# Moving the differential heads' ratio of row sums to GpSimd in layer 0 of a two-layer encoder, with the splitting of queries and keys divided over three steps

## The chip, the cores and the metric

The kernel runs on 8 cores of one Trainium2 chip. The metric is the device time of the slowest core, in microseconds (us). Each core computes one tile of 128 output rows by itself; no data go between cores. TensorE (PE in the profile, PEld for its weight loads), VectorE (DVE), ScalarE (ACT), GpSimd (POOL) and SyncE (SP, which issues most transfers) each run their own instruction list in order and wait for one another by semaphores.

## The reference, cut to what matters

Two layers. In each, `h = RMSNorm(x)` is projected to queries, keys and values of two groups of heads; eight grouped-query heads and four differential heads attend; the result goes through an output projection, and a SwiGLU feed-forward follows. The change touches the differential heads:

```python
s1 = jnp.einsum('bqhd,bshd->bhqs', q1b, k1).astype(jnp.float32) * scale
s2 = jnp.einsum('bqhd,bshd->bhqs', q2b, k2).astype(jnp.float32) * scale
p = (jax.nn.softmax(s1, axis=-1) - lam * jax.nn.softmax(s2, axis=-1)).astype(v.dtype)
return jnp.einsum('bhqs,bshe->bqhe', p, v)
...
o_d = (rms_norm(o_d, diff_sub_norm, DIFF_NORM_EPS) * (1.0 - lambda_init)).reshape(B, S, DIFF_V)
```

Since the output of a differential head is normalised by its own root mean square, the kernel forms `exp(s1) - ratio * exp(s2)` with `ratio = lam * sum(exp(s1)) / sum(exp(s2))`, and a common factor drops out later.

## The kernel before, in words

A core holds 512 tokens in four tiles of 128, its own tile first. Layer 0 computes all four tiles (the keys and values of layer 1 need them), layer 1 only its own. Matrices are split into a high and a low part in fp32r so that three matmuls give nearly fp32 accuracy.

Attention in layer 0 is 32 **steps**: 8 pairs of heads by 4 tiles of queries. Steps 0 to 15 belong to grouped-query heads, steps 16 to 31 to the differential heads (pairs 4 to 7, one differential head each). The order is written out by hand for each engine in a function `attention_step`, and the engines run a software pipeline over it. For a differential step k the work is:

- TensorE: the two score products of step k (`scores`, into two of four banks; line 1477 of the trace), later a transposition of the combined probabilities (L1482), then the product with the values (L1490). The products of an output pair are transposed again (L1545) once four tiles are normalised.
- VectorE: the row maxima of step k (`row_max`, L1141), later `combine`: reciprocals of both row sums (`inverse_sums`, L1146), the ratio (L1154) and `prob0 = prob1 * ratio + prob0` over 512 columns (L1157); then the low part of the transposed probabilities (`probT_low`, L1162) and, once in four steps, `mixT_low` (L1173, L1175).
- ScalarE: two exponentials with their row sums (`exp`, L765), a squared sum used later as an epsilon (`eps_row`, L797), the high part of the transposed probabilities (L770), and the squares and copy of the output (`take_output`, L786 and L788).
- GpSimd: for each differential step `head_rms`: an addition (L560), a power of -0.5 (L562) and a scaling of the 128x128 output by it (L602); and for each pair `split_pair`, which makes the high parts of queries and keys (L579, L584, casts of 128x512) and the low parts (L586, L590, subtractions of 128x512).

The order within VectorE's list in the differential steps is: `row_max(e+2)`, `combine(e+1)`, sometimes `mixT_low(e)`, `probT_low(e)`. ScalarE's is `eps_row(e)`, high part of step e, the exponentials of step e+2, `take_output(e-1)`. TensorE's is `scores(e+2)`, transposition of step e (which waits for its combine), product of step e-1. `scores` of the first step of a pair waits for both low parts of that pair (`q_split`, `k_split`); every `scores(e)` waits for the exponentials of step e-2. GpSimd's list in turn e has, before, the whole of `split_pair(p+1)` in every fourth turn (when e+2 is a multiple of 4), then `head_rms(e-1)`.

After step 29 TensorE also computes pieces of the output projection (`out_half0`, L1385 to L1387) between the last steps. The output projection and the feed-forward follow, then layer 1, which has four differential steps of its own.

Of the kernel before, what the change touches and what calls it, by code (L numbers as in the profile page):

```python
# [15 lines left out]
F32 = mybir.dt.float32  # L16
# [3 lines left out]
ALU = mybir.AluOpType  # L20
# [4 lines left out]
P = 128  # L25
# [5 lines left out]
NQ = (T, 1)  # L31
# [5 lines left out]
PAIRS = 8  # L37
GQ = 4
COLS = 512
ROWS = 8  # L40
# [151 lines left out]
def steps(l):  # L192
    return PAIRS * NQ[l]
# [10 lines left out]
def k_index(p):  # L204

    return p // 2 if p < GQ else p - 2


def norm_event(l, m, t):

    return (0, T + NQ[0], 2 * T + NQ[0] + NQ[1])[l] + (T if m else 0) + t
# [5 lines left out]
def build(nc, x_seq, w_in, w_out, gqa_q_norm, gqa_k_norm, lam_vectors, sub_gains, gains, w_gate_up, w_down,  # L217
          ident_c, rope_c, laminit_c, y):
    ctx = ExitStack()
    with ctx:  # L220
        def sb(name, shape, dt=F32, where=ctx):
            return where.enter_context(nc.sbuf_tensor(name, shape, dt))
# [36 lines left out]
        lam_dif = sb("lam_dif", [P, L])  # L259
# [14 lines left out]
        neg_half = sb("neg_half", [P, 8])  # L274
        eps_col = sb("eps_col", [P, 8])
# [99 lines left out]
        inv_done = Signal("inv_done", steps(0))  # L375
        eps_row_done = Signal("eps_row_done", steps(0) // 2)
        ratio_done = Signal("ratio_done", steps(0) // 2)
# [170 lines left out]
        def _(pool):  # L548
            pool.memset(ones, 1.0).then_inc(pool_consts.sem, 1)
            pool.memset(neg_half[:, :], -0.5).then_inc(pool_consts.sem, 1)  # L550
            pool.memset(eps_col[:, :], EPS).then_inc(pool_consts.sem, 1)

# [16 lines left out]
            def split_pair(l, p):  # L569

                cols = slice(0, NQ[l] * P)
                b = p % 2
                if p < GQ:
                    pool.wait_ge(qkT_done.sem, qkT_done.at(l, ROTATED[l][G_Q, NQ[l] - 1]))
                else:
                    pool.wait_ge(qkT_done.sem, qkT_done.at(l, ROTATED[l][G_DK, T - 1]))
                if p >= 2:
                    pool.wait_ge(scores_done.sem, scores_done.at(l, (p - 1) * NQ[l] - 1))
                pool.tensor_copy(q_hi[:, b, cols], qkT[:, p, cols]).then_inc(q_hi_done.sem, 1)  # L579
                i = k_index(p)  # L580
                new = p >= GQ or p % 2 == 0
                kb = i % 2
                if new:
                    pool.tensor_copy(k_hi[:, kb, :], qkT[:, 8 + i, :]).then_inc(k_hi_done.sem, 1)  # L584
                pool.wait_ge(q_hi_done.sem, q_hi_done.at(l, p))
                pool.tensor_tensor(q_lo[:, b, cols], qkT[:, p, cols], q_hi[:, b, cols].bitcast(F32),  # L586
                                   ALU.subtract).then_inc(q_split.sem, 1)
                if new:
                    pool.wait_ge(k_hi_done.sem, k_hi_done.at(l, i))
                    pool.tensor_tensor(k_lo[:, kb, :], qkT[:, 8 + i, :], k_hi[:, kb, :].bitcast(F32),  # L590
                                       ALU.subtract).then_inc(k_split.sem, 1)

# [17 lines left out]
            pool.wait_ge(pool_consts.sem, 3)  # L610
            for l in range(L):
# [15 lines left out]
                if l == 0:  # L627
                    split_pair(l, 0)
                    split_pair(l, 1)
# [316 lines left out]
        def _(dve):  # L946
# [201 lines left out]
            def combine(l, e):  # L1148
# [761 lines left out]
```

## Time and profile before

| | |
|---|---|
| median of 3 runs | 882.58 us (877.94 to 883.22) |
| span of the profiled execution, slowest core | 876.9 us |
| spans of the eight cores | 871.3 to 876.9 us |
| TensorE busy (matmul) | 834.5 us, 95% |
| VectorE busy | 534.7 us, 61% |
| ScalarE busy | 404.2 us, 46% |
| GpSimd busy | 141.3 us, 16% |
| largest shares of the chain that ended last | TensorE 71%, VectorE 19%, transfers 2%, ScalarE 2%, GpSimd 1% |

A row of the profile's timeline gives the start in us from the beginning of the span, the duration in us, engine, line and operation, then output and inputs by the program's names with the shape; in brackets stands how long the engine had been idle, and what it waited for. The chain of waits is followed back from the last instruction; a piece in it counts only the part of an instruction that lies on the chain. TensorE's busy share is an average over stages with different limits; the change lies between 183 and 243 us, in the differential steps of layer 0.

### The profile page before, as it was taken

The page shows a single profiled execution, that of the slowest core. Times are in us where ns is not written, and L with a number is a line of the kernel's source. Part 1 is how long each engine was busy: PE and PEld are TensorE (multiplying, and loading weights), DVE is VectorE, ACT ScalarE, POOL GpSimd, SP SyncE. Part 2 cuts the span into 40 slices and gives each one's busy share as a digit, 9 for nine tenths or more (in the row PEclk, how much of TensorE's full clock was granted, in tenths as well). Part 3 has the DMA queues.
Part 4 walks back from the last instruction along what each step waited for, and adds up shares of the span by engine and source line. Part 5 has one row for each costly group of instructions (what it writes and reads, how often), then busy time and mean ns, then how long its engine had stood idle before and what let it go on. Part 6 is the DMA issues. An engine that isn't in the chain of part 4 may idle for free.

```text
span 876.9 us, 12586 instructions; the slowest of 8 cores (871.3 to 876.9 us)
## 1 busy us (share of the span) xinstructions
PE 834.5 (95%) x5046; PEld 686.5 (78%) x5046; DVE 534.7 (61%) x735; ACT 404.2 (46%) x714; POOL 141.3 (16%) x173
## 2 busy tenths in 40 slices
PE   5899999998999999999999999999999998799996
PEld 4788877866788888888888888888888776578775
DVE  5657469899754543343343343343278599689994
ACT  5443329888633522222213213223155548688772
POOL 2132002137411000000000000000011000635551
PEclk9999999999999999999999999999999999999998
DMA  8833220000032733323323323323026506799970
GB/s 203 250 97 100 92 93 6 3 1 2 1 99 69 192 97 96 96 73 120 97 73 120 96 73 120 96 74 118 25 73 195 190 2 205 250 292 334 312 239 24
DMA packets 85580, 102.99 MB, mean 117 GB/s; under 512 B 3473, under 2 KB 53009, under 8 KB 85522
## 3 DMA queue, kind: packets, MB, share of 16 engines
q1 hardware_dynamic: 84944, 100.09, 36.9%
q0 software_dynamic: 576, 2.10, 0.8%
q8 instruction: 40, 0.66, 0.3%
q14 instruction: 18, 0.15, 0.1%
q10 hardware_dynamic: 2, 0.00, 0.0%
HBM read 101.65 MB, written 0.52 MB: 117 GB/s over the span
## 4 chain that ended last, share of the span: by engine, by line
PE 71%; DVE 19%; DMA 2%; ACT 2%; issue 2%; SPq 1%; POOL 1%; DVEq 0%; POOLq 0%; ACTq 0%
PE bank L1385 12%; PE bank L1387 12%; PE bank L1386 12%; PE bank L1634 9%; PE bank L1636 9%; PE bank L1635 9%; DVE w_lo L951 9%; PE bank L1490 3%; DVE neg_max L1141 3%; DMA w_raw<-in_w_in 2%; DVE probT L1162 2%; PE bank L1482 2%; DVE stage L1157 1%; PE bank L1477 1%; PE bank L1429 1%
## 5 line engine op out<-in xcount | busy, mean ns | idle before, releaser
L669 ACT ACTIVATE w_hi<-w_raw 128x1024 fp32r<-128x1024 f32 x161 | 168.4, 1058 | 308.3 <-PE bank L1636 149.9
L951 DVE TENSOR_TENSOR w_lo<-w_raw,w_hi 128x1024 fp32r<-128x1024 f32 x149 | 202.8, 1378 | 160.9 <-ACT w_hi L669 160.2
L1385 PE MATMUL bank<-w_hi,hT 128*128 128x512 f32 (+1 forms) x448 | 172.3, 385 | 2.8 <-ACT stage L744 2.4
L1387 PE MATMUL bank<-w_hi,hT 128*128 128x512 f32 (+1 forms) x448 | 168.3, 376 | 0.0
L1386 PE MATMUL bank<-w_lo,hT 128*128 128x512 f32 (+1 forms) x448 | 168.1, 375 | 0.0
L1634 PE MATMUL bank<-hT,w_hi 128*128 128x512 f32 (+1 forms) x368 | 140.0, 381 | 0.1
L1635 PE MATMUL bank<-hT,w_hi 128*128 128x512 f32 (+1 forms) x368 | 139.8, 380 | 0.0
L1636 PE MATMUL bank<-hT,w_lo 128*128 128x512 f32 (+1 forms) x368 | 139.8, 380 | 0.0
L1385 PEld LDWEIGHTS bank<-w_hi,hT 128*128 128x128 f32 x448 | 86.4, 193 | 19.0 <-ACT stage L744 2.8
L1387 PEld LDWEIGHTS bank<-w_hi,hT 128*128 128x128 f32 x448 | 85.9, 192 | 15.2
L1386 PEld LDWEIGHTS bank<-w_lo,hT 128*128 128x128 f32 x448 | 86.6, 193 | 13.8
L1385 PE MATMUL bank<-w_hi,actT_hi 128*128 128x512 f32 x220 | 85.9, 391 | 0.2 <-DVE actT_lo L1243 0.2
L1387 PE MATMUL bank<-w_hi,actT_lo 128*128 128x512 f32 x220 | 85.6, 389 | 0.0
L1386 PE MATMUL bank<-w_lo,actT_hi 128*128 128x512 f32 x220 | 85.6, 389 | 0.0
L1634 PEld LDWEIGHTS bank<-hT,w_hi 128*128 128x128 f32 x368 | 69.2, 188 | 13.3 <-DVE hT L997 0.4
L1635 PEld LDWEIGHTS bank<-hT,w_hi 128*128 128x128 f32 x368 | 69.2, 188 | 13.2
L1636 PEld LDWEIGHTS bank<-hT,w_lo 128*128 128x128 f32 x368 | 69.2, 188 | 13.1
L560 POOL TENSOR_TENSOR ms<-ss,eps_col 128x1 f32<-128x1 f32 x13 | 2.7, 204 | 411.8 <-ACT junk L686 411.8
L1490 PEld LDWEIGHTS bank<-v,probT 128*128 128x128 f16 x1200 | 51.1, 99 | 15.3 <-issue 6.9
L1490 PE MATMUL bank<-v,probT 128*128 128x64 bf16 (+1 forms) x1200 | 56.7, 203 | 4.7 <-DVE probT L1162 3.8
L1256 DVE TENSOR_TENSOR x<-x,bank 128x512 f32<-128x512 f32 x48 | 32.7, 685 | 44.7 <-PE bank L1387 44.7
L765 ACT ACTIVATE stage<-bank,neg_max 128x512 f32<-128x512 f32 x80 | 54.3, 688 | 8.5 <-DVE neg_max L1141 8.4
(122 smaller groups left out, 1029.0 us busy)
## 6 DMA issues: line engine op xcount, KB each, us to landing
w_raw<-in_w_gate_up SPq DMA_DIRECT2D x75, 512.0 KB, 4.8
w_raw<-in_w_down SPq DMA_DIRECT2D x37, 512.0 KB, 4.8
w_raw<-in_w_in SPq DMA_DIRECT2D x36, 512.0 KB, 4.5
w_raw<-in_w_out SPq DMA_DIRECT2D x13, 512.0 KB, 3.8
stage<-in_w_gate_up SPq DMA_DIRECT2D x7, 512.0 KB, 7.0
x<-in_w_gate_up SPq DMA_DIRECT2D x6, 512.0 KB, 7.0
x<-in_w_down SPq DMA_DIRECT2D x6, 512.0 KB, 9.4
x<-in_x_seq SPq DMA_DIRECT2D x4, 512.0 KB, 8.2
```

What stands on the lines that cost most here:

```text
L669: act.activation(w_hi[SPLIT_SLOT[n]][:, :], w_raw[RAW_SLOT[n]], ACT.Copy).then_inc(w_hi_done.sem, 1)
L765: act.activation(prob[:, b, h, :], bank[:, 2 * b + h, :], ACT.Exp, bias=neg_max[:, b, h:h + 1], accum_out=row_sum[:, e % ROWS, h:h + 1]).t ...
L951: dve.tensor_tensor(w_lo[s][:, :], w_raw[RAW_SLOT[n]], w_hi[s][:, :].bitcast(F32), ALU.subtract).then_inc(w_lo_done[0].sem, 1)
L1141: dve.tensor_reduce(neg_max[:, b, :], bank[:, 2 * b:2 * b + 2, :], AX.X, ALU.max, negate=True).then_inc(max_done.sem, 1)
L1256: dve.tensor_tensor(xs, xs, bank[:, down_bank(g, c, t), :], ALU.add).then_inc(down_added.sem, 1)
L1385: pe.matmul(out, a_hi, b_hi, start=first, stop=False)
L1386: pe.matmul(out, a_hi, b_lo, start=False, stop=False)
L1387: return pe.matmul(out, a_lo, b_hi, start=False, stop=last)
L1490: last = pe.matmul(out, probT[:, b, a, k, :], v[i][:, k, vcol:vcol + width], start=(k, a, i) == terms[0], stop=(k, a, i) == terms[-1])
L1634: pe.matmul(o, hi[:, k, :], a_hi, start=k == 0, stop=False)
L1635: pe.matmul(o, hi[:, k, :], a_lo, start=False, stop=False)
L1636: last = pe.matmul(o, lo[:, k, :], a_hi, start=False, stop=k == KT - 1)
```

## The change

Two things move. First, in layer 0 VectorE no longer forms the ratio. GpSimd does, in a new function `sums_ratio(e)`: the row sum of the second exponential to the power -1, then one `tensor_scalar` that multiplies by the first row sum and by lambda, both of them per-partition scalars. VectorE's `combine` waits for the semaphore of that result. Layer 1 keeps the old form. Second, `split_pair` becomes three functions. For pairs 5, 6 and 7 (turns e >= 14) they are placed in three successive turns, each behind `sums_ratio(e+2)` and ahead of `head_rms(e-1)`: high parts first, the queries' low part next, the keys' low part in the third. For the pairs before, all three stay in one turn.

```diff
-            def split_pair(l, p):
-
-                cols = slice(0, NQ[l] * P)
+            def split_pair_high(l, p):
+
                 b = p % 2
...
                 if p >= 2:
                     pool.wait_ge(scores_done.sem, scores_done.at(l, (p - 1) * NQ[l] - 1))
-                pool.tensor_copy(q_hi[:, b, cols], qkT[:, p, cols]).then_inc(q_hi_done.sem, 1)
-                i = k_index(p)
-                new = p >= GQ or p % 2 == 0
-                kb = i % 2
-                if new:
-                    pool.tensor_copy(k_hi[:, kb, :], qkT[:, 8 + i, :]).then_inc(k_hi_done.sem, 1)
+                pool.tensor_copy(q_hi[:, b, :], qkT[:, p, :]).then_inc(q_hi_done.sem, 1)
+                if new_keys(p):
+                    i = k_index(p)
+                    pool.tensor_copy(k_hi[:, i % 2, :], qkT[:, 8 + i, :]).then_inc(k_hi_done.sem, 1)
+
+            def split_pair_q_low(l, p):
+
+                b = p % 2
                 pool.wait_ge(q_hi_done.sem, q_hi_done.at(l, p))
-                pool.tensor_tensor(q_lo[:, b, cols], qkT[:, p, cols], q_hi[:, b, cols].bitcast(F32),
+                pool.tensor_tensor(q_lo[:, b, :], qkT[:, p, :], q_hi[:, b, :].bitcast(F32),
                                    ALU.subtract).then_inc(q_split.sem, 1)
-                if new:
+
+            def split_pair_k_low(l, p):
+
+                if new_keys(p):
+                    i = k_index(p)
                     pool.wait_ge(k_hi_done.sem, k_hi_done.at(l, i))
...
+            def sums_ratio(l, e):
+
+                c = e % ROWS
+                d = e - GQ * NQ[l]
+                pool.wait_ge(exp_done.sem, exp_done.at(l, 2 * e + 1))
+                pool.tensor_tensor(inv_sum[:, c, 1:2], row_sum[:, c, 1:2], neg_one[:, :],
+                                   ALU.pow).then_inc(share_done.sem, 1)
+                pool.wait_ge(share_done.sem, share_done.at(l, d))
+                pool.tensor_scalar(ratio[:, c:c + 1], inv_sum[:, c, 1:2], row_sum[:, c, 0:1], lam_dif[:, l:l + 1],
+                                   ALU.mult, ALU.mult).then_inc(ratio_done.sem, 1)
...
                 for e in range(-1, steps(l) + 1):
 
-                    if l == 0 and (e + 2) % nq == 0 and 2 <= (e + 2) // nq + 1 < PAIRS:
-                        split_pair(l, (e + 2) // nq + 1)
+                    if l == 0 and GQ * nq <= e + 2 < steps(l):
+                        sums_ratio(l, e + 2)
+                    p, turn = divmod(e + 2, nq)
+                    if l == 0 and 2 <= p + 1 < PAIRS:
+                        if turn == 0:
+                            split_pair_high(l, p + 1)
+                        if turn == (1 if e >= GQ * nq - 2 else 0):
+                            split_pair_q_low(l, p + 1)
+                        if turn == (2 if e >= GQ * nq - 2 else 0):
+                            split_pair_k_low(l, p + 1)
                     if e - 1 >= GQ * nq:
                         head_rms(l, e - 1)
...
-                inverse_sums(l, e)
-                dve.wait_ge(inv_done.sem, inv_done.at(l, e))
-                dve.scalar_tensor_tensor(ratio[:, c:c + 1], row_sum[:, c, 0:1], lam_dif[:, l:l + 1],
-                                         inv_sum[:, c, 1:2], ALU.mult, ALU.mult).then_inc(ratio_done.sem, 1)
+                if l:
+                    inverse_sums(l, e)
+                    dve.wait_ge(inv_done.sem, inv_done.at(l, e))
+                    dve.scalar_tensor_tensor(ratio[:, c:c + 1], row_sum[:, c, 0:1], lam_dif[:, l:l + 1],
+                                             inv_sum[:, c, 1:2], ALU.mult, ALU.mult).then_inc(ratio_done.sem, 1)
                 dve.wait_ge(ratio_done.sem, ratio_done.at(l, d))
```

A constant `neg_one` is set at the start, and a semaphore `share_done` lies between the two operations of the ratio.

VectorE's list around steps 16 and 17, before (`stage<-stage,ratio` is the combining over 512 columns, `neg_max` the row maxima):

```order
L1154 SCALAR_TENSOR_TENSOR ratio<-row_sum,lam_dif,inv_sum 128x1
L1157 SCALAR_TENSOR_TENSOR stage<-stage,ratio 128x512
L1162 SCALAR_TENSOR_TENSOR probT<-bank,map_scale,probT 128x512
L1141 TENSOR_REDUCE neg_max<-bank 128x2
L1146 RECIPROCAL inv_sum<-row_sum 128x2
L1154 SCALAR_TENSOR_TENSOR ratio<-row_sum,lam_dif,inv_sum 128x1
L1157 SCALAR_TENSOR_TENSOR stage<-stage,ratio 128x512
```

The same place after the change:

```order
L1192 SCALAR_TENSOR_TENSOR stage<-stage,ratio 128x512
L1197 SCALAR_TENSOR_TENSOR probT<-bank,map_scale,probT 128x512
L1175 TENSOR_REDUCE neg_max<-bank 128x2
L1192 SCALAR_TENSOR_TENSOR stage<-stage,ratio 128x512
```

The reciprocal and the ratio have left the list; five instructions of a step are now three.

GpSimd's list in turns 17 and 18, before (head norm of step 16, the whole splitting of pair 6, head norm of step 17):

```order
L560 TENSOR_TENSOR oms<-oss,eps_row 128x1
L562 TENSOR_TENSOR orstd<-oms,neg_half 128x1
L602 TENSOR_SCALAR mix<-mix,orstd 128x128
L579 CAST q_hi<-qkT 128x512
L584 CAST k_hi<-qkT 128x512
L586 TENSOR_TENSOR q_lo<-qkT,q_hi 128x512
L590 TENSOR_TENSOR k_lo<-qkT,k_hi 128x512
L560 TENSOR_TENSOR oms<-oss,eps_row 128x1
L562 TENSOR_TENSOR orstd<-oms,neg_half 128x1
L602 TENSOR_SCALAR mix<-mix,orstd 128x128
```

After the change, turn 18 and most of turn 19 (`inv_sum` and `ratio` are the new pair of operations):

```order
L611 TENSOR_TENSOR inv_sum<-row_sum,neg_one 128x1
L614 TENSOR_SCALAR ratio<-inv_sum,row_sum,lam_dif 128x1
L586 CAST q_hi<-qkT 128x512
L589 CAST k_hi<-qkT 128x512
L568 TENSOR_TENSOR oms<-oss,eps_row 128x1
L570 TENSOR_TENSOR orstd<-oms,neg_half 128x1
L626 TENSOR_SCALAR mix<-mix,orstd 128x128
L611 TENSOR_TENSOR inv_sum<-row_sum,neg_one 128x1
L614 TENSOR_SCALAR ratio<-inv_sum,row_sum,lam_dif 128x1
L595 TENSOR_TENSOR q_lo<-qkT,q_hi 128x512
```

Each ratio now stands in one queue with a piece of the splitting and a head norm, and the next ratio stands behind both.

## Rows read from the trace of the kernel before

**Rows 1.** Busy time by engine in layer 0's differential steps.

```profile
core 1: us, PE busy (x) PEld busy (x) DVE busy (x) ACT busy (x) POOL busy (x), PEclk, DMA share, GB/s
...
183.00:229.00 46.00, 40.85 (x462) 30.39 (x462) 44.64 (x79) 39.60 (x128) 23.86 (x41) 1.00 0.01 2
```

**Rows 2.** Chain of waits, differential steps: start us, us, engine, tile, line.

```profile
186.76 0.75 DVE stage L1157
...
199.25 0.75 DVE stage L1157
200.00 0.66 DVE probT L1162
200.66 1.13 DVE neg_max L1141
201.80 0.08 DVE inv_sum L1146
...
201.90 0.23 DVE ratio L1154
...
202.16 0.80 DVE stage L1157
...
208.02 0.75 DVE stage L1157
...
211.33 0.98 DVE ratio L1154
...
224.66 0.75 DVE stage L1157
```

**Rows 3.** Timeline of GpSimd (POOL), same stretch: start us, us.

```profile
193.63 0.19 POOL L560 TENSOR_TENSOR oms<-oss,eps_row 128x1 f32<-128x1 f32 x1 [12.18 <-ACT junk L786]
193.90 0.56 POOL L562 TENSOR_TENSOR orstd<-oms,neg_half 128x1 f32<-128x1 f32 x1
194.56 0.61 POOL L602 TENSOR_SCALAR mix<-mix,orstd 128x128 f32<-128x128 f32 x1
195.13 0.61 POOL L579 CAST q_hi<-qkT 128x512 fp32r<-128x512 f32 x1
...
196.27 1.70 POOL L586 TENSOR_TENSOR q_lo<-qkT,q_hi 128x512 fp32r<-128x512 f32 x1
197.93 1.27 POOL L590 TENSOR_TENSOR k_lo<-qkT,k_hi 128x512 fp32r<-128x512 f32 x1
199.16 0.19 POOL L560 TENSOR_TENSOR oms<-oss,eps_row 128x1 f32<-128x1 f32 x1
199.43 1.01 POOL L562 TENSOR_TENSOR orstd<-oms,neg_half 128x1 f32<-128x1 f32 x1
...
208.13 1.11 POOL L579 CAST q_hi<-qkT 128x512 fp32r<-128x512 f32 x1
...
211.01 1.27 POOL L590 TENSOR_TENSOR k_lo<-qkT,k_hi 128x512 fp32r<-128x512 f32 x1
...
224.44 0.61 POOL L602 TENSOR_SCALAR mix<-mix,orstd 128x128 f32<-128x128 f32 x1
```

**Rows 4.** Timeline of ScalarE: first exponential of three steps, one row-sum read.

```profile
198.67 0.69 ACT L765 ACTIVATE stage<-bank,neg_max 128x512 f32<-128x512 f32 x1 [0.39 <-DVE neg_max L1141]
...
199.92 0.20 ACT L765 ACTIVATION_READ_ACCUMULATOR stage<-bank,neg_max 128x1 f32 x1
...
201.83 0.69 ACT L765 ACTIVATE stage<-bank,neg_max 128x512 f32<-128x512 f32 x1 [0.39 <-DVE neg_max L1141]
...
204.78 0.69 ACT L765 ACTIVATE stage<-bank,neg_max 128x512 f32<-128x512 f32 x1 [0.32 <-DVE neg_max L1141]
```

**Rows 5.** Timeline of VectorE, last steps of the stretch.

```profile
227.57 0.75 DVE L1157 SCALAR_TENSOR_TENSOR stage<-stage,ratio 128x512 f32<-128x512 f32 x1
```

**Rows 6.** Timeline of TensorE, end of the stretch.

```profile
229.13 1.28 PE L1490 MATMUL bank<-v,probT 128*128 128x128 bf16 x20
230.22 0.48 PE L1385 MATMUL bank<-w_hi,hT 128*128 128x512 f32 x1
```

More of the change, by code:

```diff
@@ L206, in k_index, with new_keys @@
     return p // 2 if p < GQ else p - 2
+def new_keys(p):
+    return p >= GQ or p % 2 == 0
 def norm_event(l, m, t):
@@ L274, in build @@
         neg_half = sb("neg_half", [P, 8])
+        neg_one = sb("neg_one", [P, 1])
         eps_col = sb("eps_col", [P, 8])
@@ L374, in build @@
         exp_done = Signal("exp_done", 2 * steps(0))
-        inv_done = Signal("inv_done", steps(0))
+        inv_done = Signal("inv_done", steps(0) // 2)
         eps_row_done = Signal("eps_row_done", steps(0) // 2)
+        share_done = Signal("share_done", steps(0) // 2)
         ratio_done = Signal("ratio_done", steps(0) // 2)
@@ L551, in _ @@
             pool.memset(eps_col[:, :], EPS).then_inc(pool_consts.sem, 1)
+            pool.memset(neg_one[:, :], -1.0).then_inc(pool_consts.sem, 1)
             def load_gain(i):
@@ L578, in split_pair @@
                     pool.wait_ge(scores_done.sem, scores_done.at(l, (p - 1) * NQ[l] - 1))
[L579 to L584 removed]
+                pool.tensor_copy(q_hi[:, b, :], qkT[:, p, :]).then_inc(q_hi_done.sem, 1)
[4 more added lines that the diff above has]
+                b = p % 2
                 pool.wait_ge(q_hi_done.sem, q_hi_done.at(l, p))
[L586 removed]
+                pool.tensor_tensor(q_lo[:, b, :], qkT[:, p, :], q_hi[:, b, :].bitcast(F32),
                                    ALU.subtract).then_inc(q_split.sem, 1)
[L588 removed]
+            def split_pair_k_low(l, p):
+                if new_keys(p):
+                    i = k_index(p)
                     pool.wait_ge(k_hi_done.sem, k_hi_done.at(l, i))
[L590 removed]
+                    pool.tensor_tensor(k_lo[:, i % 2, :], qkT[:, 8 + i, :], k_hi[:, i % 2, :].bitcast(F32),
                                        ALU.subtract).then_inc(k_split.sem, 1)
+            def sums_ratio(l, e):
[7 more added lines that the diff above has]
+                                   ALU.mult, ALU.mult).then_inc(ratio_done.sem, 1)
             def head_rms(l, e):
@@ L608, in low @@
                                    ALU.subtract).then_inc(w_lo_done[1].sem, 1)
-            pool.wait_ge(pool_consts.sem, 3)
+            pool.wait_ge(pool_consts.sem, 4)
             for l in range(L):
@@ L627, in _ @@
                 if l == 0:
-                    split_pair(l, 0)
-                    split_pair(l, 1)
+                    for p in range(2):
+                        split_pair_high(l, p)
+                        split_pair_q_low(l, p)
+                        split_pair_k_low(l, p)
                 for e in range(-1, steps(l) + 1):
-                    if l == 0 and (e + 2) % nq == 0 and 2 <= (e + 2) // nq + 1 < PAIRS:
-                        split_pair(l, (e + 2) // nq + 1)
+                    if l == 0 and GQ * nq <= e + 2 < steps(l):
[8 more added lines that the diff above has]
+                            split_pair_k_low(l, p + 1)
                     if e - 1 >= GQ * nq:
```

## Prediction

> **What bounds the kernel now.** I read the shares of the engines first. TensorE is busy for 95% of the span, but that is a mean over stages, and the change lies in one of 46 us, the differential steps of layer 0. So the table of windows for that stretch comes next [rows 1]: VectorE is busy for 44.64 of 46.00 us, TensorE for 40.85, ScalarE for 39.60, GpSimd for 23.86, at a full granted clock. The limit here is VectorE. The chain of waits of the same stretch [rows 2] shows it: between two combines it runs on VectorE alone, 0.66 for the low part, 1.13 for the row maxima, then the reciprocal, the ratio and the next combine. From 199.25 to 202.16 a step takes 2.91 us. From the end of the maxima (201.80) to the combine (202.16) 0.36 us pass, and these go away with the change. VectorE's step would be 2.91 - 0.36 = 2.55.
>
> ScalarE would be next: from 201.83 to 204.78 it starts the same work 2.95 later, and 0.32 of that was waiting for the maxima [rows 4], so its own step is 2.63. That alone would be a gain of about 0.3 a step.
>
> **What the change adds on GpSimd.** It gets two instructions a step, on a queue that holds more than the window's 52% suggests, because each ratio must be ready at its combine.
>
> - The power is the operation of the head norm, with the same shape: from its start to the next instruction 194.56 - 193.90 = 0.66 [rows 3], waiting for its own semaphore included.
> - The scalar multiplication of 128x1 is in no row. From below it is bounded by the addition of 128x1, 0.19, from above by the same operation over 128 columns, 0.61 [rows 3]. I take the middle, 0.40, since the short form saves columns but has one scalar more. So a ratio R = 1.06, bounds 0.85 and 1.27.
> - A head norm H = 195.13 - 193.63 = 1.50 [rows 3].
> - The splitting of a pair: both casts 196.27 - 195.13 = 1.14, the queries' low part 1.23 to the next instruction when nothing disturbs it, the keys' 199.16 - 197.93 = 1.23 [rows 3]; together 3.60.
>
> Dividing the splitting over three turns removes nothing; it only keeps 3.60 from standing ahead of one ratio. Four steps of pairs 5 and 6 (combines 20 to 23 and 24 to 27) ask of GpSimd 4 x 1.06 + 4 x 1.50 + 3.60 = 13.84 us. Before, two such groups took 224.66 - 199.25 = 25.41 [rows 2], 12.7 each. GpSimd, not VectorE, would set the pace, and the ratio is the last thing that ends ahead of a combine.
>
> **Collisions.** An instruction of GpSimd that is taken up while VectorE combines (two SBUF inputs) waits until the combine ends. The power at 199.43 stands under the combine of 199.25 to 200.00 and takes 1.01 instead of 0.56; the cast at 208.13, under the combine from 208.02, takes 1.11 instead of 0.61; the queries' low part at 196.27 takes 1.70, 0.43 more than the 1.27 of its neighbour [rows 2, 3]. It works the other way too: the ratio on VectorE at 211.33, with GpSimd's subtraction from 211.01, takes 0.98 instead of 0.23 [rows 2, 3]. Today this happens about twice in four steps. After the change VectorE begins the combine at the moment the ratio is ready, which is when GpSimd takes its next instruction, so it should happen in each turn: mean (0.45 + 0.50 + 0.43) / 3 = 0.46, times four, 1.84. A group is then 15.68, and two 31.36.
>
> An instruction already under way is not stretched: the scaling at 224.44 and the combine at 224.66 keep 0.61 and 0.75 [rows 2, 3]. The Trainium skill (Advanced Engine Details and Errata, VectorE Performance Modes) says that GpSimd instructions and Vector instructions on both ports block each other, and (GPSIMD Engine Reference, Key points) counts those with two SBUF inputs in. Read to the letter, each turn would cost the whole 0.75 of a combine, 0.29 more than by the rows; that is a rival below.
>
> **The first and the last steps.** Combines 16 to 20 each come 0.36 earlier for VectorE, 1.8 in all, and there are no head norms yet in turns 14 to 16. Against it, both low parts of pair 5 now fall on combines 17 and 18; I charge each 0.75, the loss seen at 211.33. That leaves a gain of 0.3, with bounds from 1.8 (no collision) to a loss of 0.5 (scores of step 20 wait for the keys' low part, which ends later than today). From combine 28 to 29 the step was 227.57 - 224.66 = 2.91 [rows 2, 5]; now it is 1.06 + 1.50 + 0.46 = 3.02, a loss of 0.1. After combine 29 the product at 229.13 starts, and from 230.22 TensorE has matmuls of the output projection between the steps [rows 6], which cover what is late in steps 30 and 31. Combine 29 itself has no such cover, so its delay passes to the end.
>
> Costed at nothing: one more constant at the start (GpSimd then waits for sums); the unchanged splitting of pairs 0 to 4; layer 1, where the code is the same; the longer order of `mixT_low` and TensorE, which have the slack of a GpSimd-bound step (VectorE 2.55 against 3.02). Without that cover `mixT_low` would cost 0.66 once in four steps. Weights for the output projection are asked for long before, and no queue of transfers is passed.
>
> **The sum.** -0.3 + (31.36 - 25.41) + 0.1 = +5.8 us. The profiled execution's span of 876.9 becomes 882.7; the median of the runs shown is 5.7 above that span, so I forecast 882.58 + 5.8 = 888.4. With R at its bounds the nine turns give 1.9 either way: 886.5 to 890.3.
>
> **The rivals.**
>
> - *GpSimd keeps up (not slower).* Its turns drift against the combines and do not collide. A group then asks 13.84, or 13.0 with a ratio of 0.85. Two groups lose 2.3 or 0.6, the last step wins 0.35, the start 1.8. The time is 882.7 or 881.0. For it speaks that exponentials end at 200.12, two us before their neighbour's combine [rows 2, 4], so there is room for one ratio ahead of it; against it, that room is taken by the head norm before. It decides at 12.7 us of GpSimd work a group: below that, the change wins. Chance 0.25.
> - *The scalar multiplication is dear.* Two per-partition scalars at 1.0 instead of 0.40 put 0.6 on nine turns: 888.4 + 5.4 = 893.8. No row has that form; 0.61 with 128 columns and one scalar speaks against it. Chance 0.13.
> - *A full combine is lost in each turn.* GpSimd pays 0.75 rather than 0.46, nine times: 888.4 + 2.6 = 891.0. The rows at 199.43 and 208.13 speak against it, since both began early in a combine and lost 0.45 and 0.50. This is the rule quoted above. Chance 0.07.
> - *A gain of the whole amount.* 16 steps x 0.36 = 5.8 is all that leaves VectorE, so 876.8 is the floor; ScalarE's 2.63 keeps it from that. Chance 0.02.
>
> **How the numbers follow.** The forecast has 0.53. Measurements of this kernel can tell about 1%, 8.8 us, from no change. Faster by over 1% would need more than the floor gives: 0.01. Slower by over 1% is above 891.4: the dear multiplication and the half of the full exclusion that lies above it, with noise 0.18. The rest, 0.81, is within 1%. The range must reach to 881.0 on the side of the rival that keeps up; above, it takes in the dear multiplication with noise, 895. The likeliest case's own range is 886.5 to 890.3.
>
> **What would show it.** If right: in the stretch after 183 us GpSimd is busy for over 80%; combines in VectorE's list are preceded by idle time that ends with the ratio, 0.4 or more in a plain step and over 1 in steps with splitting; two groups take about 31 us; the power after a ratio takes about 1.0 rather than 0.56; ScalarE and TensorE wait longer, nothing else moves. If the power stays at 0.56 throughout, the collisions were wrong. If the multiplication shows 0.2 or 0.6 and more, R was. If VectorE has no idle time ahead of combines and the step is 2.6, the whole queue argument is wrong. A change outside 183 to 243 us would be one that I do not see.

## The result and the profile after

The changed kernel takes 883.93 us (median of 20 runs), the kernel before 881.88 us beside it on the same chip. The ratio is 1.0049, with a 95% interval of 1.0029 to 1.0070: 4.3 us more, 2.6 to 6.2. Forecast were 5.8 more, with a range from 881.0 to 895 us. In some executions of either kernel some cores run at a lower granted clock: the slowest of these are left out of every ratio, but not out of the two medians, and in the profiled one, where it was cores 0 and 1 (some 10 us longer than the others), I read core 3, whose span is 879.6 us (873.5 before).

```profile
span 889.8 us, 12587 instructions; the slowest of 8 cores (877.2 to 889.8 us)
PE 848.4 (95%) x5046; PEld 698.3 (78%) x5046; DVE 523.5 (59%) x703; ACT 405.1 (46%) x714; POOL 153.1 (17%) x206
...
PE 82%; DVE 7%; POOL 3%; DMA 2%; ACT 2%; issue 2%; SPq 1%; POOLq 0%; DVEq 0%; ACTq 0%
```

That is the page of the changed kernel. GpSimd is busy for 12 us more than before and VectorE for 11 less, and in the chain that ended last VectorE's share falls from 19% to 7%, while GpSimd's grows from 1% to 3% and TensorE's from 71% to 82%.

The table of windows of the changed kernel answers to [rows 1]:

```profile
core 3: us, PE busy (x) PEld busy (x) DVE busy (x) ACT busy (x) POOL busy (x), PEclk, DMA share, GB/s
183.00:229.00 46.00, 36.95 (x392) 28.27 (x389) 39.71 (x43) 33.72 (x108) 38.43 (x66) 0.93 0.01 1
202.00:206.00 4.00, 1.93 (x24) 1.55 (x24) 3.39 (x4) 2.49 (x9) 3.71 (x7) 1.00 0.00 0
216.00:220.00 4.00, 2.12 (x21) 1.48 (x18) 3.52 (x3) 2.04 (x9) 3.76 (x6) 0.91 0.01 2
220.00:225.00 5.00, 3.93 (x22) 2.91 (x21) 3.86 (x4) 2.17 (x9) 4.53 (x10) 0.50 0.00 0
```

GpSimd is busy for 38.43 of 46 us, 84%, where it was 23.86. VectorE, which had 1.4 us free, has 6. The clock column was not expected to change: TensorE's granted clock is 0.93 of full over the stretch and 0.50, the lower of its two levels, from 220 to 225. GpSimd's timeline answers to [rows 3]:

```profile
199.59 0.57 POOL L611 TENSOR_TENSOR inv_sum<-row_sum,neg_one 128x1 f32<-128x1 f32 x1
200.26 0.34 POOL L614 TENSOR_SCALAR ratio<-inv_sum,row_sum,lam_dif 128x1 f32<-128x1 f32 x1
200.56 1.27 POOL L595 TENSOR_TENSOR q_lo<-qkT,q_hi 128x512 fp32r<-128x512 f32 x1
201.78 0.64 POOL L568 TENSOR_TENSOR oms<-oss,eps_row 128x1 f32<-128x1 f32 x1
202.50 0.55 POOL L570 TENSOR_TENSOR orstd<-oms,neg_half 128x1 f32<-128x1 f32 x1
203.16 0.60 POOL L626 TENSOR_SCALAR mix<-mix,orstd 128x128 f32<-128x128 f32 x1
203.73 0.57 POOL L611 TENSOR_TENSOR inv_sum<-row_sum,neg_one 128x1 f32<-128x1 f32 x1
```

And VectorE's answers to [rows 2]:

```profile
200.64 1.74 DVE L1192 SCALAR_TENSOR_TENSOR stage<-stage,ratio 128x512 f32<-128x512 f32 x1 [1.20 <-POOL ratio L614]
...
204.78 1.73 DVE L1192 SCALAR_TENSOR_TENSOR stage<-stage,ratio 128x512 f32<-128x512 f32 x1 [0.61 <-POOL ratio L614]
...
208.92 0.75 DVE L1192 SCALAR_TENSOR_TENSOR stage<-stage,ratio 128x512 f32<-128x512 f32 x1 [0.61 <-POOL ratio L614]
...
223.54 1.23 DVE L1175 TENSOR_REDUCE neg_max<-bank 128x2 f32<-128x1024 f32 x1 [0.58 <-PE bank L1512]
```

Three of four combines now wait for GpSimd's ratio, 0.6 to 1.2 us. GpSimd takes up the next instruction of its list, a subtraction at 200.56, at the same moment, 0.08 ahead of the combine at 200.64, and the combine takes 1.74 instead of 0.75. In these turns GpSimd's own list runs without a pause: from 199.59 to the next power at 203.73 it is 4.14 us, where a step of VectorE took 2.91.

One measure serves for all that follows: the time from the end of the combine of step 16 to that of step 29. It is 40.8 us in the kernel before. The changed kernel's cores take 46.9 to 48.1, with a median of 47.8, so **this stage has lost 6.9 us**, more than the whole kernel has. The measure does not see what happens to combine 16 itself; where that matters it is given beside it.

### The profile page after: what moved, and what is told of

It is laid out like the page before. It is cut to its first block, busy times and chain, and to the rows that moved or that the text cites. A ratio compares the mean times of both kernels' runs of the same rounds, so it can differ in the third digit from the quotient of the medians.

```text
span 889.8 us, 12587 instructions; the slowest of 8 cores (877.2 to 889.8 us)
## 1 busy us (share of the span) xinstructions
PE 848.4 (95%) x5046; PEld 698.3 (78%) x5046; DVE 523.5 (59%) x703; ACT 405.1 (46%) x714; POOL 153.1 (17%) x206
## 4 chain that ended last, share of the span: by engine, by line
PE 82%; DVE 7%; POOL 3%; DMA 2%; ACT 2%; issue 2%; SPq 1%; POOLq 0%; DVEq 0%; ACTq 0%
PE bank L1420 15%; PE bank L1422 15%; PE bank L1421 15%; PE bank L1669 9%; PE bank L1671 9%; PE bank L1670 9%; PE bank L1525 4%; DMA w_raw<-in_w_in 2%; PE bank L1517 2%; PE bank L1512 2%; DVE neg_max L1175 1%; DVE w_lo L985 1%; DVE probT L1197 1%; PE bank L1447 1%; PE bank L1464 1%
## 5 line engine op out<-in xcount | busy, mean ns | idle before, releaser
L985 DVE TENSOR_TENSOR w_lo<-w_raw,w_hi 128x1024 fp32r<-128x1024 f32 x149 | 194.6, 1320 | 168.6 <-ACT w_hi L703 167.4
L1420 PE MATMUL bank<-w_hi,hT 128*128 128x512 f32 (+1 forms) x448 | 174.0, 388 | 2.1 <-POOL w_lo L631 1.0
L1422 PE MATMUL bank<-w_hi,hT 128*128 128x512 f32 (+1 forms) x448 | 170.3, 380 | 0.0
L1421 PE MATMUL bank<-w_lo,hT 128*128 128x512 f32 (+1 forms) x448 | 170.2, 380 | 0.0
L1420 PEld LDWEIGHTS bank<-w_hi,hT 128*128 128x128 f32 x448 | 88.0, 196 | 18.3 <-POOL w_lo L631 1.8
L1422 PEld LDWEIGHTS bank<-w_hi,hT 128*128 128x128 f32 x448 | 87.7, 196 | 15.1
L1420 PE MATMUL bank<-w_hi,actT_hi 128*128 128x512 f32 x220 | 88.5, 402 | 0.1
L1422 PE MATMUL bank<-w_hi,actT_lo 128*128 128x512 f32 x220 | 88.3, 401 | 0.0
L1421 PE MATMUL bank<-w_lo,actT_hi 128*128 128x512 f32 x220 | 88.2, 401 | 0.0
L1525 PEld LDWEIGHTS bank<-v,probT 128*128 128x128 f16 x1200 | 52.1, 99 | 14.2 <-issue 6.6
L1291 DVE TENSOR_TENSOR x<-x,bank 128x512 f32<-128x512 f32 x48 | 32.8, 686 | 46.1 <-PE bank L1422 46.0
```

Of the source, the lines that this page charges most:

```text
L985: dve.tensor_tensor(w_lo[s][:, :], w_raw[RAW_SLOT[n]], w_hi[s][:, :].bitcast(F32), ALU.subtract).then_inc(w_lo_done[0].sem, 1)
L1291: dve.tensor_tensor(xs, xs, bank[:, down_bank(g, c, t), :], ALU.add).then_inc(down_added.sem, 1)
L1420: pe.matmul(out, a_hi, b_hi, start=first, stop=False)
L1421: pe.matmul(out, a_hi, b_lo, start=False, stop=False)
L1422: return pe.matmul(out, a_lo, b_hi, start=False, stop=last)
L1525: last = pe.matmul(out, probT[:, b, a, k, :], v[i][:, k, vcol:vcol + width], start=(k, a, i) == terms[0], stop=(k, a, i) == terms[-1])
```

## The experiments

All ratios are to the kernel before. The columns are the ratio with its interval, the time from combine 16 to 29 with its range over the cores, and TensorE's granted clock over that stretch.

| kernel | ratio (95%) | 16 to 29, us | clock |
|---|---|---|---|
| before | 1 | 40.8 | 1.00 |
| changed | 1.0049 (1.0029 to 1.0070) | 46.9 to 48.1 | 0.86 to 0.93 |
| splitting not divided | 1.0058 (1.0044 to 1.0073) | 48.1 to 50.2 | 0.83 to 0.93 |
| splitting divided, ratio on VectorE | 0.9975 (0.9961 to 0.9988) | 41.3 | 1.00 |
| little splitting | 0.9937 (0.9922 to 0.9951) | 38.7 to 39.5 | 1.00 |
| power twice | 1.0109 (1.0096 to 1.0123) | 52.0 to 53.3 | 0.84 to 0.90 |
| TensorE kept busy | 0.9996 (0.9935 to 1.0058) | 46.1 | 1.00 |
| ratio on both engines | 1.0066 (1.0038 to 1.0094) | 45.6 to 48.6 | 0.89 to 0.96 |
| norm ahead of ratio | 1.0058 (1.0037 to 1.0079) | 46.3 to 47.9 | 0.86 to 0.96 |
| one norm a pair | 0.9949 (0.9892 to 1.0005) | 40.2, one core 41.8 | 1.00, one core 0.96 |
| the same again | 0.9984 (0.9968 to 0.9999) | 40.2 | 1.00 |
| constant alone | 0.9949 (0.9850 to 1.0049) | 40.8, two cores 41.3 | 1.00, two cores 0.82 |
| the same again | 0.9975 (0.9956 to 0.9994) | 40.8 | 1.00 |
| change, no new buffer | 1.0062 (0.9979 to 1.0145) | 46.4 to 47.8 | 0.86 to 0.96 |

**The two halves of the change apart.** First the ratio on GpSimd with the splitting in one turn:

```diff
-                        if turn == (1 if e >= GQ * nq - 2 else 0):
+                        if turn == 0:
                             split_pair_q_low(l, p + 1)
-                        if turn == (2 if e >= GQ * nq - 2 else 0):
+                        if turn == 0:
                             split_pair_k_low(l, p + 1)
```

> The changed kernel with the splitting of each pair in one turn again, behind the ratio; the ratio stays on GpSimd. Queue theory (GpSimd's work for four steps, 4 ratios + 4 head norms + one splitting, sets the pace): the work is the same, so combines 20 to 28 still take 31 to 33 us (25.4 before) and the time is 4 to 7 us above the kernel before (ratio 1.005 to 1.008); only the place of the waits changes, one long wait of VectorE of 3 to 4 us a group. Rival (dividing the splitting is what bounds the loss): 8 us or more above before.

Then the divided splitting with the ratio left on VectorE:

```diff
-                    if l == 0 and GQ * nq <= e + 2 < steps(l):
-                        sums_ratio(l, e + 2)
...
-                if l:
-                    inverse_sums(l, e)
+                inverse_sums(l, e)
...
```

> The splitting over three turns alone; VectorE forms the ratio as before. Queue theory: GpSimd has 9.6 us of work in a group that takes VectorE 12.7, so the time is within 1 us of before (ratio 0.998 to 1.002). Rival (the keys' low part comes later and holds up the scores of the next pair): combine 20 or 24 at least 1 us late and 2 to 4 us in all.

The ratio's move is the costly half. Both the time (1.0058) and combines 20 to 28 (31.2 to 33.4 us) came as the queue theory had them for the undivided kernel. There, one combine in four waits for the whole of the splitting, as VectorE's timeline of that kernel shows:

```profile
204.78 0.75 DVE L1192 SCALAR_TENSOR_TENSOR stage<-stage,ratio 128x512 f32<-128x512 f32 x1 [3.66 <-POOL ratio L614]
...
207.66 0.75 DVE L1192 SCALAR_TENSOR_TENSOR stage<-stage,ratio 128x512 f32<-128x512 f32 x1 [0.34 <-POOL ratio L614]
```

Dividing spreads 3.66 over three turns and saves 0.9 us of the stage in the median core (48.7, divided 47.8): 2.1 in steps 16 to 20, of which 1.4 are lost again from 20 to 28. The sum of GpSimd's work is what it was. Alone, dividing costs the stage 0.5. The rival had the scores of step 20 wait for the keys' low part, but VectorE has no wait there. What grows is its own ratio of step 20, which meets the low part of the queries in its new place:

```profile
196.01 1.28 POOL L595 TENSOR_TENSOR q_lo<-qkT,q_hi 128x512 fp32r<-128x512 f32 x1
196.09 1.23 DVE L1186 SCALAR_TENSOR_TENSOR ratio<-row_sum,lam_dif,inv_sum 128x1 f32<-128x1 f32 x1
```

In the kernel before the same instruction takes 0.47, so 0.76 are lost, and a part comes back later. Yet this second kernel is 2.2 us *faster* than the one before, just outside what I had expected (0.998 to 1.002). Nothing in the stage explains that; the constant, below, does.

**GpSimd's work made smaller, and larger.** The splitting of pairs 5 to 7 on 4 columns instead of 512:

```diff
+                n = 4 if p > GQ else TOK
-                pool.tensor_copy(q_hi[:, b, :], qkT[:, p, :]).then_inc(q_hi_done.sem, 1)
+                pool.tensor_copy(q_hi[:, b, 0:n], qkT[:, p, 0:n]).then_inc(q_hi_done.sem, 1)
...
```

> The changed kernel where the splitting of pairs 5, 6 and 7 covers 4 of 512 columns; the rest of it is left out, so those scores use parts of an older pair. Queue theory: 3.6 us a group fall to about 0.9, a turn is 0.97 + 1.50 + a collision of 0.46, a group 12.3 to 12.7; combines 20 to 28 take 24.5 to 25.5, the time is 1 us below to 1 above before. Rival (the two operations of the ratio alone cost it, by their latency behind the exponentials): combines 20 to 28 stay at 30 or more.

And a second power in every ratio:

```diff
+                pool.tensor_tensor(inv_sum[:, c, 0:1], row_sum[:, c, 1:2], neg_one[:, :], ALU.pow)
                 pool.tensor_tensor(inv_sum[:, c, 1:2], row_sum[:, c, 1:2], neg_one[:, :],
```

> The changed kernel with the power of each ratio done twice, 0.57 us more in each turn. Queue theory: each of some 12 turns that GpSimd bounds gets 0.57 longer, so 6 to 7 us above the changed kernel, 10 to 12 above before (ratio 1.012 to 1.014). Rival (GpSimd has slack between turns and collisions alone cost the time): at most 2 us above the changed kernel.

The stage follows GpSimd's work. With little splitting combines 20 to 28 take 25.4 us in the median core, as expected and as long as before the change: GpSimd's list of 10.4 us a group, collisions of 1.5 and a pause of 0.55 still make up 12.5. The 39 us of the whole stage are less than before because steps 16 to 20, with few head norms yet, take 10.7 instead of 12.5. The kernel is 5.5 us faster than before, where 1 either way was expected; the constant, below, has its part in that. With a second power in each turn, which adds 0.53, the stage grows by 4.7 us over the changed kernel in the median core, and the whole kernel by 5.3 (1.0109 against 1.0049), somewhat less than the 6 to 7 expected. A stage bound by VectorE would have hidden the power.

**One head norm a pair.** Less work of another kind: three instructions over four steps' data instead of twelve.

```diff
+            def pair_rms(l, p):
...
+                pool.tensor_tensor(oms[:, c], oss[:, c], eps_row[:, c], ALU.add).then_inc(oms_done.sem, T)
...
+                pool.tensor_tensor(orstd[:, c], oms[:, c], neg_half[:, 0:T], ALU.pow).then_inc(orstd_done.sem, T)
...
+                pool.tensor_tensor(mix[:, s:s + T, :], mix[:, s:s + T, :], spread(orstd[:, c], 2, P),
+                                   ALU.mult).then_inc(mix_diff.sem, T)
```

The norm of pairs 4 to 6 is formed this way; the last pair keeps a norm a step. The splitting is placed one turn later.

> The ratio stays on GpSimd, but the head norm of pairs 4 to 6 is done once a pair over four tiles (one addition, one power, one multiplication of 128x512: about 0.27 + 1.2 + 1.3 = 2.8 us instead of 6.0), and the splitting begins one turn earlier. Queue theory: a group asks 3.9 + 2.8 + 3.6 = 10.3 us of GpSimd, less than ScalarE's 11.1; only the turn with the norm comes late, by about 1 us; combines 20 to 28 take 23.5 to 25 and the time is 1 to 5 us below the kernel before. Rival (every ratio behind the exponentials costs the step its latency, whatever the queue): still 29 us or more for those eight steps.

> The kernel with one head norm a pair instead of one a step, once more, for a ratio with a narrow interval. Theory: GpSimd then has time for the ratio, the stage takes 40.2 us against 40.8 before and 47.8 after the change, and the constant's place gives 2 us: 2 to 3.5 us less than the kernel before, a ratio of 0.996 to 0.998, below 1 with its whole interval. Rival (the ratio's transfer to GpSimd cannot pay, since the longer norm is late for the output): 1.000 or more.

GpSimd's timeline in this kernel:

```profile
198.44 0.55 POOL L611 TENSOR_TENSOR inv_sum<-row_sum,neg_one 128x1 f32<-128x1 f32 x1 [1.27 <-ACT stage L819]
199.10 0.34 POOL L614 TENSOR_SCALAR ratio<-inv_sum,row_sum,lam_dif 128x1 f32<-128x1 f32 x1
199.40 0.20 POOL L635 TENSOR_TENSOR oms<-oss,eps_row 128x4 f32<-128x4 f32 x1
199.74 1.37 POOL L637 TENSOR_TENSOR orstd<-oms,neg_half 128x4 f32<-128x4 f32 x1
201.24 1.04 POOL L640 TENSOR_TENSOR mix<-mix,orstd 128x512 f32<-128x512 f32 x1
```

Four norms take 202.23 - 199.40 = 2.83 us here, 6.0 one by one. A group of four steps then asks 4 x 0.97 + 2.83 + 3.6 = 10.3 us of GpSimd, under the 12.7 that VectorE took, and GpSimd again waits for ScalarE ahead of a ratio (1.27). The stage takes 40.2 us on 15 of the 16 cores of both runs, 0.6 less than before the change. But combine 16, where the measure begins, now meets the queries' low part and takes 1.52: from the end of the row maxima ahead of it to its own end pass 2.36 us, 2.04 before. So moving the ratio pays 0.3 here, and not the 4 or 5 that 0.36 a step would be: the head norm of a pair stands ahead of one ratio in four (the combine at 203.25 waits 1.24), and one combine in four still meets a subtraction. Combines 20 to 28, for which 23.5 to 25 was expected, take 25.8, against 25.4 before. The kernel as a whole is 1.4 us faster than before (0.1 to 2.8), which is no more than the constant alone gives, so it does not show a gain of the ratio's move.

**Does the combine have to wait for the ratio?** In this kernel VectorE keeps both instructions, and GpSimd forms the same ratio once more, for nobody:

```diff
+            def shadow_ratio(l, e):
...
+                pool.wait_ge(exp_done.sem, exp_done.at(l, 2 * e + 1))
+                pool.tensor_tensor(shadow[:, c, 0:1], row_sum[:, c, 1:2], neg_one[:, :], ALU.pow).then_inc(share_done.sem, 1)
+                pool.wait_ge(share_done.sem, share_done.at(l, e - GQ * NQ[l]))
+                pool.tensor_scalar(shadow[:, c, 1:2], shadow[:, c, 0:1], row_sum[:, c, 0:1], lam_dif[:, l:l + 1],
+                                   ALU.mult, ALU.mult)
```

> The kernel before, with VectorE keeping its reciprocal and its ratio; GpSimd in addition forms the same ratio in a buffer that nobody reads, at the same places as after the change (power, wait for the exponentials' sum, scalar multiplication), with the constant at the place it has there. The splitting stays whole. Tells the load and the collisions on GpSimd from the wait for the ratio. Theory (a ratio awaited at each combine turns GpSimd's lateness into VectorE's): a group of four asks 4 x 0.97 + 4 x 1.4 + 3.6 = 13.1 us of GpSimd, above VectorE's 12.7, but only norms and splitting are awaited now, and those have slack of a step; from combine 16 to 29 it takes 41 to 44 us, not 47.8, and the granted clock stays at 1.00. Rival (what costs is the port: GpSimd's extra instructions slow VectorE's own): 46 us or more, and combines or row maxima that are longer than 0.75 and 1.13 in many steps. Time against the kernel before: -1 to +2 us by the theory (the constant's place gives about 2 back), +3 or more by the rival.

My expectation failed. The stage takes 45.6 to 48.6 us, as after the change, though no combine waits for GpSimd. The rival's time came, and its sign in part: most combines keep 0.75, but combines and ratios of the 13 steps together take VectorE 15.4 us in the median core against 14.2 before. So 1.2 of the 6.3 us lost are the port itself. TensorE's timeline shows where more of them go:

```profile
208.21 0.71 PE L1560 MATMUL bank<-ident,mix 128*128 128x128 f32 x4 [2.34 <-POOL mix L615]
208.71 1.06 PE L1497 MATMUL bank<-ident,stage 128*128 128x128 f32 x4
209.56 2.34 PE L1505 MATMUL bank<-v,probT 128*128 128x128 bf16 x20
```

and VectorE's what follows from it:

```profile
212.95 1.22 DVE L1156 TENSOR_REDUCE neg_max<-bank 128x2 f32<-128x1024 f32 x1 [1.67 <-PE bank L1492]
214.09 0.15 DVE L1161 RECIPROCAL inv_sum<-row_sum 128x2 f32<-128x2 f32 x1
214.28 1.02 DVE L1169 SCALAR_TENSOR_TENSOR ratio<-row_sum,lam_dif,inv_sum 128x1 f32<-128x1 f32 x1
215.34 1.72 DVE L1172 SCALAR_TENSOR_TENSOR stage<-stage,ratio 128x512 f32<-128x512 f32 x1
```

The last head norm of a pair is late by now, and TensorE, whose list has the transposition of the pair's output there, stands for 2.34 us with everything behind it: the next transposition, the product, the scores. The clock then falls (0.58 from 208 to 212; the product of 20 matmuls takes 2.34 instead of 1.28), the scores are late, the row maxima wait 1.67, and then both of VectorE's two-input instructions fall on the undivided subtractions (1.02 and 1.72). The load on GpSimd reaches the end here through the head norm, which it also feeds, and through the port. The combine's wait for the ratio is one way and not the only one. How the 6.3 us divide beyond the 1.2 was not measured.

**Order on GpSimd.** The head norm of a step moved ahead of the next ratio:

```diff
+                    if l == 0 and e - 2 >= GQ * nq:
+                        head_rms(l, e - 2)
                     if l == 0 and GQ * nq <= e + 2 < steps(l):
                         sums_ratio(l, e + 2)
...
-                    if e - 1 >= GQ * nq:
+                    if e - 1 >= GQ * nq and (l or e == steps(l)):
                         head_rms(l, e - 1)
```

> The changed kernel; in layer 0 GpSimd does the head norm of a step ahead of the next ratio's wait rather than behind the ratio and a piece of the splitting, so it can be done while the exponentials are still running. Theory (GpSimd is short of time altogether: it works without a pause in these turns): the order alone gives at most the pauses, which are 0.4 us in three or four turns; combine 16 to 29 takes 46 to 49 us, and the kernel stays 3 to 5 us over the one before. Rival (GpSimd has the time, and only the ratio's place behind norm and splitting hurts): 43 us or less, and no slower than the kernel before.

Nothing changes that the runs could tell, 46.3 to 47.9 and 1.0058. GpSimd has hardly a pause that another order could fill.

**The clock.** TensorE is given 6 further matmuls in three turns of four from step 20 to 27, into a bank that is free there, so that it works where it would wait:

```diff
+                if l == 0 and first_diff + 4 <= e < first_diff + 12 and e % 4 < 3:
...
+                    for _ in range(6):
+                        pe.matmul(bank[:, BANK_T + (e - 1) % 2, P:4 * P], v[0][:, 0, 0:P], v[0][:, 0, P:4 * P],
+                                  start=True, stop=True)
```

> The changed kernel with six more matmuls of 128x384 columns on TensorE in steps 20 to 22 and 24 to 26, into columns of the output banks that nothing reads, ahead of the wait for the combine. Clock theory (TensorE waits for late combines, its granted clock falls to 0.5 for a few us, and that adds to the loss): the clock stays at 1.00 in the stretch, combines 20 to 28 take 31.4 instead of 32.4 to 33.5, and 1 to 2 us come back. Rival (the clock lies off the path, GpSimd's queue alone sets the pace): the clock stays up and the stretch keeps its length within 0.3 us.

The granted clock is 1.00 and the stage takes 46.1 us on all eight cores, where the changed kernel's differ (median 47.8). So 1.7 of the 6.9 us are the clock. How it comes about shows in the changed kernel's timeline of TensorE:

```profile
214.25 1.28 PE L1525 MATMUL bank<-v,probT 128*128 128x128 bf16 x20
...
218.22 0.66 PE L1517 MATMUL bank<-ident,stage 128*128 128x128 f32 x4 [1.78 <-DVE stage L1192]
218.97 2.05 PE L1525 MATMUL bank<-v,probT 128*128 128x128 bf16 x20
221.85 0.80 PE L1512 MATMUL bank<-k_hi,q_hi 64*128 64x512 f32 x2 [0.83 <-issue]
```

It waits 1.78 for the late combine, having been busy for 2.12 us of the four from 216 to 220, and the next product takes 2.05 instead of 1.28 and the scores 0.80 instead of 0.50. They are then late themselves: the row maxima at 223.54 wait 0.58 for them. What lets the clock fall is shown only in part. On the same core TensorE had also waited 1.79 ahead of 202.43 and was busy for 1.93 of the four us from 202 to 206, and its clock stayed at 1.00. The whole kernel's ratio is too wide (0.9935 to 1.0058) to show 1.7 us; the stage's time shows it. The same run gives the queue's price by itself: steps 20 to 28 take 31.3 us, against 25.4 before (expected 31.4).

**The constant.** The kernel before, with the 4 bytes that the change needs, and nothing that uses them:

```diff
         neg_half = sb("neg_half", [P, 8])
+        neg_one = sb("neg_one", [P, 1])
         eps_col = sb("eps_col", [P, 8])
```

> The kernel before with the new tile of one column allotted where the change has it, and used by nothing: all tiles behind it in memory move, no instruction changes. In all four builds with the tile so far, the layer-0 feed-forward is 3.4 us longer and the layer-1 feed-forward 5 to 6 us shorter than before. Placement theory: both differences appear here, the differential steps are as before (40.8 us from combine 16 to 29), and the time is 2 us below before (ratio 0.997 to 0.999). Rival (they come from the instructions of GpSimd, by the length of its program): no difference to before.

> The kernel before with a constant of 4 bytes a partition that nothing uses, set out ahead of the buffers that follow it, once more, for a ratio with a narrow interval. Theory (the place of the buffers in SBUF changes both feed-forward stages, +3.4 us in layer 0 and -5.5 in layer 1): 2 us less than the kernel before, a ratio of 0.997 to 0.999, and 40.8 us from combine 16 to 29. Rival (the two changes of the stages came with the other edits or with disturbed runs): 1.000, and both stages as before.

And the whole change with the constant put into a buffer that was there already, so that no other moves:

```diff
+        neg_one = ms_half
...
-        neg_one = sb("neg_one", [P, 1])
```

> The changed kernel with the constant -1 kept in a tile that exists already, so that memory is laid out as before. Placement theory: the feed-forwards take what they took before, the differential steps keep the whole loss of 6 to 7 us, and the time is 6 to 7 us above before (ratio 1.0065 to 1.008) instead of 4.3. Rival: the same as the changed kernel, ratio 1.005.

Four bytes that nobody reads make the kernel 2.2 us faster (0.5 to 3.9). They come ahead of other buffers, and no instruction changes with them. Layer 0's feed-forward gets slower, by 3.4 us from its first gated product to layer 1's first row maxima (424.9 before, 428.3 with the constant, 424.9 in the changed kernel without it), and the stretch from there to the end faster, 155.4 us in the median core before, 149.5 with it, 155.4 in the changed kernel without it. The groups of lines show both, first the kernel before (TensorE from 330 to 700 us, VectorE from 735 to 875):

```profile
L1386 PE MATMUL bank<-w_lo,actT_hi 128*128 128x512 f32 x160 | 62.2, 389 | 0.0
...
L951 DVE TENSOR_TENSOR w_lo<-w_raw,w_hi 128x1024 fp32r<-128x1024 f32 x36 | 66.0, 1875 | 4.1 <-ACT w_hi L669 4.1
```

then the kernel with the constant alone:

```profile
L1387 PE MATMUL bank<-w_lo,actT_hi 128*128 128x512 f32 x160 | 62.9, 393 | 0.0
...
L952 DVE TENSOR_TENSOR w_lo<-w_raw,w_hi 128x1024 fp32r<-128x1024 f32 x36 | 60.7, 1725 | 3.0 <-ACT w_hi L670 2.9
```

and the change without the new buffer:

```profile
L985 DVE TENSOR_TENSOR w_lo<-w_raw,w_hi 128x1024 fp32r<-128x1024 f32 x36 | 65.6, 1864 | 2.4 <-ACT w_hi L703 2.4
```

A matmul of layer 0 takes 393 ns instead of 389. The weights' low part on VectorE averages 1725 instead of 1875, 5.3 us over these 36 (4.6 with its two smaller groups of 16). Both go with the buffer and not with the change. The average doesn't mean that the instruction itself is faster. It mixes undisturbed ones of 1.21 with others that meet the same work on GpSimd, as in the kernel before:

```profile
820.36 1.21 DVE L951 TENSOR_TENSOR w_lo<-w_raw,w_hi 128x1024 fp32r<-128x1024 f32 x1
838.05 3.31 POOL L607 TENSOR_TENSOR w_lo<-w_raw,w_hi 128x1024 fp32r<-128x1024 f32 x1 [4.12 <-ACT w_hi L669]
839.61 2.83 DVE L951 TENSOR_TENSOR w_lo<-w_raw,w_hi 128x1024 fp32r<-128x1024 f32 x1
```

The undisturbed one takes 1.21 with the constant too. So the two engines meet in another way there, and that this is what shortens the stretch by 5.9 is likely, not shown. Which of the buffers does it, and by what means, stays open; I only moved all of them together.

**The account.** Stage at full clock 46.1 - 40.8 = +5.3; clock +1.7; reciprocal and ratio gone ahead of combine 16, -0.4 (from the end of the maxima ahead of it to its own end 2.04, now 1.67); from combine 29 to the first gated product +0.1 (67.5, now 67.6); constant -2.2. That is +4.5, and 4.3 was measured. With 2.6 to 6.2 as its interval the measurement can't vouch for each term.

## Why the prediction was right, and which of its steps were not

**The limit moves to GpSimd: right.** GpSimd is busy for 84% (over 80% was said), of four combines one waits 1.2 for the ratio, two wait 0.6 and one hardly waits, and the kernels with more and less work on GpSimd follow it. The rival that GpSimd keeps up was said to decide at 12.7 us of GpSimd work a group. That holds only if collisions and pauses are counted with the work: a list of 10.4 us (little splitting) gives a group as long as before, and with 10.3 (one norm a pair) the gain is 0.3 us in all.

**The price of a turn: right in the sum, with two terms off that nearly cancel.** Forecast was 15.68 a group and 31.36 for two; measured was 31.3 at full clock, and 33.1 in the changed kernel itself. By [rows 3] a norm was 1.50 and the splitting 3.60; they took 1.49 and 3.6. The ratio was sized at 1.06 and took 200.56 - 199.59 = 0.97: the multiplication of 128x1, put at the middle of its bounds, takes 0.34 (0.30 to the next instruction) and not 0.40. Not foreseen was a pause: once in four steps GpSimd waits about 0.5 for ScalarE's exponentials. Of the 5.9 us that two groups lose, GpSimd's bare list (13.4 a group) accounts for 1.4, the collisions (1.8 a group) for 3.6 and the pauses for 1.0. The longer list made GpSimd the limit, and the collisions are most of the loss.

**Collisions: right in price, wrong in form.** The loss on GpSimd is there once a turn, about 0.45, but the sign that I named, a power of about 1.0 behind the ratio, came only in the plain turns (the norm's power, 0.97 for 0.55). In the others it was the addition (0.64 for 0.19) or the second cast (1.07 for 0.61) that waited, and the ratio's own power stayed at 0.57. I had GpSimd waiting while VectorE's combine keeps its 0.75 in every turn. Where a subtraction follows the ratio, GpSimd wins the race by 0.08 and VectorE waits: 1.73. Since GpSimd set the pace this cost little by itself, but it is a part of TensorE's wait of 1.78, after which the clock fell. The Trainium skill (SBUF — State Buffer, SBUF: two separate sides) says that the pair of ports that VectorE and GpSimd share is a lock, which the one that starts first holds for its whole instruction. These rows agree in the order (200.56 before 200.64) and nearly in the amount: the subtraction ends at 201.83, 1.19 behind the combine's start, and the combine loses 0.99. The rival that each turn loses a full combine of 0.75 did not come true, because GpSimd's next instruction comes up while the combine is already under way and waits only for the rest.

**The first steps: too careful.** I gave steps 16 to 20 a gain of 0.3, with 0.75 charged twice. Combines 17 and 18 lost 0.99 and 0.17, the steps gained 0.6 (12.49 before, 11.92 after), and with the 0.4 ahead of combine 16 it is 0.9. **The last step** from 28 to 29 was to lose 0.1; it gained 0.2 (2.91, now 2.70 in most cores), but at full clock it takes 2.88.

**TensorE waits longer, and nothing else moves: wrong.** "ScalarE and TensorE wait longer" was costed at nothing. The step that failed is that TensorE's waits are free: the clock fell to its lower level behind them, and that costs 1.7 us.

**"One more constant at the start" costed at nothing: wrong** by -2.2 us. I looked for what the constant makes GpSimd wait for and not at where it pushes the other buffers. The text named a change outside 183 to 243 us as one that I would not see. It was there, in both feed-forward stages.

So two misses of opposite sign, 1.7 and -2.2, and a stage that was 0.9 cheaper than forecast at full clock. The forecast of +5.8 was as near to +4.3 as it was because the two misses nearly cancel, and that is luck.

## What to carry to other kernels

Before work goes to an engine that looks half idle, add up its whole list over one period of the pipeline, with what it will lose in collisions on a shared port (here 1.8 of 15.7 us), and compare that with the period. Where it was longer, the other order that I tried changed nothing, dividing the pieces gave 0.9 us, and it didn't help that the consumer of the moved piece could do without it. Make that list shorter first (four norms in one instruction each), and don't expect the whole of what the bound engine sheds: here it was 0.3 us of a possible 5. When two builds differ by some tenths of a per cent, time one that has only the new buffers in the old program, or the effect of their place will be taken for that of the change.

## What the runs showed of the hardware that was not expected

- A buffer of 4 bytes a partition, allotted ahead of others and never used, changes fp32 matmuls of 512 columns in layer 0 from 389 to 393 ns, and the mean of VectorE's subtraction of 128x1024 in layer 1 from 1875 to 1725 ns, though an undisturbed one takes 1.21 us either way.
- TensorE's granted clock fell to its lower level after a wait of 1.78 us, with TensorE busy for 2.12 of four us; 16 us earlier on the same core, after a wait of 1.79 and with 1.93 of four us busy, it had stayed at 1.00. The same stage with matmuls in the gaps kept full clock.
- On GpSimd a power of 128x4 takes 1.37 us and one of 128x1 0.55; a scaling of 128x512 takes 1.04 and one of 128x128 0.60. Much of a small instruction there does not depend on its size.
- A combine of two SBUF inputs that starts 0.08 us behind a subtraction of 128x512 on GpSimd takes 1.73 us instead of 0.75, and VectorE's ratio of 128x1 in the same place 1.23 instead of 0.22; GpSimd's subtraction keeps its 1.27.
